# Moving the down-projection's weight buffers off a multiple of 256 bytes

### Which function is being tuned?

```
def swiglu(x, wgu, wd):
    gate, up = jnp.split(x @ wgu, 2, axis=-1)
    return (jax.nn.silu(gate) * up) @ wd

h = h + 0.5 * swiglu(rms_norm(h, ffn1_norm[i]), ffn1_wgu[i], ffn1_wd[i])
```

### What was edited?

New offsets of eight buffers.

Only offsets change, in `macaron_kernel`. No instruction is added, taken away or moved, no wait changes, and no size.

```
@@ -199,14 +199,14 @@
         t_hi = sb("t_hi", [P, 4, 4, HS], f32r, sh)
         t_lo = sb("t_lo", [P, 4, 4, HS], f32r, sh + 16 * K1)
         t_raw = sb("t_raw", [P, 4, 4, HS], f32, sh + 16 * K1)
-        wn_hi = sb("wn_hi", [P, 1536], f32r, sh + 32 * K1)
-        wn_lo = sb("wn_lo", [P, 1536], f32r, sh + 38 * K1)
-        hid_hi = sb("hid_hi", [P, 5, S], f32r, sh + 44 * K1)
-        hid_lo = sb("hid_lo", [P, 5, S], f32r, sh + 54 * K1)
-        n3_hi = sb("n3_hi", [P, 2048], f32r, sh + 64 * K1)
-        n3_lo = sb("n3_lo", [P, 2048], f32r, sh + 72 * K1)
+        wn_hi = sb("wn_hi", [P, 1536], f32r, sh + 52 * K1 + 64)
+        wn_lo = sb("wn_lo", [P, 1536], f32r, sh + 58 * K1 + 192)
+        hid_hi = sb("hid_hi", [P, 5, S], f32r, sh + 32 * K1)
+        hid_lo = sb("hid_lo", [P, 5, S], f32r, sh + 42 * K1)
+        n3_hi = sb("n3_hi", [P, 2048], f32r, sh + 64 * K1 + 256)
+        n3_lo = sb("n3_lo", [P, 2048], f32r, sh + 72 * K1 + 256)
         Gn = sb("Gn", [P, S], f32, sh + 83 * K1)
-        more_hi = sb("more_hi", [P, 2, 1536], f32r, sh + 64 * K1 + 64)
+        more_hi = sb("more_hi", [P, 2, 1536], f32r, sh + 64 * K1 + 192)
         more_lo = sb("more_lo", [P, 2, 1536], f32r, sh + 76 * K1 + 192)
         assert sh + 88 * K1 + 192 <= 229344, sh + 88 * K1
```

### Where does the old version spend its time?

How to read it: one execution, slowest core, us unless ns; L and a number is a source line. 1 busy time by engine, 2 the same in 40 slices (tenths; PEclk the granted TensorE clock), 3 DMA queues, 4 the chain that set the end, 5 groups by cost and what they waited for, 6 DMA issues and landing times.

```text
span 2098.5 us, 32639 instructions
## 1 busy us (share of the span) xinstructions
PE 2084.8 (99%) x13143; PEld 1867.3 (89%) x13143; DVE 1645.2 (78%) x2460; ACT 986.8 (47%) x1491; POOL 149.6 (7%) x114
## 2 busy tenths in 40 slices
PE   9999999999999999999999999999999999999998
PEld 7999998889888889999889999988898888999997
DVE  7998886658654789888799988766686458898885
ACT  6444444446433544444454444343464345444442
POOL 0000003100120300000110000030002111000001
PEclk9999999999999999999999999999999999999999
DMA  6333323323231343332233333243233224333321
GB/s 197 101 112 99 103 86 113 124 81 101 96 106 41 92 129 107 118 100 91 75 116 116 106 111 106 66 142 99 81 102 104 77 66 135 91 111 103 100 85 56
DMA packets 268018, 212.14 MB, mean 101 GB/s; under 512 B 7422, under 2 KB 234332, under 8 KB 267868
## 3 DMA queue, kind: packets, MB, share of 16 engines
q1 hardware_dynamic: 264608, 205.55, 31.5%
q10 hardware_dynamic: 3260, 4.51, 0.8%
HBM read 207.93 MB, written 2.10 MB: 100 GB/s over the span
## 4 chain that ended last, share of the span: by engine, by line
PE 98%; ACT 1%; issue 0%; DVE 0%; POOL 0%; POOLq 0%; DVEq 0%; ACTq 0%
PE ps L2004 21%; PE ps L2005 20%; PE ps L2006 20%; PE ps L2220 11%; PE ps L2222 11%; PE ps L2221 11%; PE ps L2493 1%; PE ps L2451 0%; PE ps L2371 0%; PE ps L2561 0%; PE ps L2298 0%; PE ps L2498 0%; PE ps L2025 0%; PE ps L2018 0%; PE ps L2047 0%
## 5 line engine op out<-in xcount | busy, mean ns | idle before, releaser
L2005 PE MATMUL ps<-hid_lo,wn_hi 128*128 128x512 f32 x640 | 251.7, 393 | 0.0
L2004 PE MATMUL ps<-hid_hi,wn_hi 128*128 128x512 f32 x640 | 251.5, 393 | 0.0
L2006 PE MATMUL ps<-hid_hi,wn_lo 128*128 128x512 f32 x640 | 249.0, 389 | 0.0
L1473 DVE SCALAR_TENSOR_TENSOR h<-ps,h 128x512 f32<-128x512 f32 x224 | 153.0, 685 | 31.3 <-PE ps L2006 31.0
L668 ACT ACTIVATE w_hi<-raw 128x2048 fp32r<-128x2048 f32 x61 | 116.8, 1915 | 123.6 <-PE ps L2006 91.4
L2220 PE MATMUL ps<-t_hi,form_hi 128*128 128x256 f32 x576 | 159.6, 277 | 0.0
L2222 PE MATMUL ps<-t_hi,form_lo 128*128 128x256 f32 x576 | 159.6, 277 | 0.0
L2220 PE MATMUL ps<-hn_hi,form_hi 128*128 128x256 f32 x576 | 159.5, 277 | 0.0
L2222 PE MATMUL ps<-hn_hi,form_lo 128*128 128x256 f32 x576 | 159.4, 277 | 0.0
L2222 PE MATMUL ps<-t_hi,more_lo 128*128 128x256 f32 x576 | 159.3, 277 | 0.0
L2221 PE MATMUL ps<-t_lo,form_hi 128*128 128x256 f32 x576 | 159.2, 276 | 0.0
(11 more groups left out here) (344 smaller groups left out, 5975.6 us busy)
## 6 DMA issues: line engine op xcount, KB each, us to landing
sraw<-in_ffn_wgu_dram SPq DMA_DIRECT2D x144, 512.0 KB, 4.9
raw<-in_ffn_wd_dram SPq DMA_DIRECT2D x48, 512.0 KB, 3.8
raw<-in_ffn_wd_dram SPq DMA_DIRECT2D x80, 256.0 KB, 4.1
raw<-in_w_in_dram SPq DMA_DIRECT2D x40, 512.0 KB, 4.4
raw<-in_cross_wkv_dram SPq DMA_DIRECT2D x32, 512.0 KB, 4.0
raw<-in_ffn_wgu_dram SPq DMA_DIRECT2D x30, 512.0 KB, 4.8
raw<-in_w_out_dram SPq DMA_DIRECT2D x16, 512.0 KB, 4.3
raw<-in_cross_wq_dram SPq DMA_DIRECT2D x16, 512.0 KB, 3.8
```

What stands on the lines that cost most here:

```text
L1473: dve.scalar_tensor_tensor(out=h[:, m, :], in0=ps[:, down_bank(c, m), :], scalar=0.5, in1=h[:, m, :], op0=ALU.mult, op1=ALU.add).then_inc( ...
L2004: pe.matmul(dst, a_hi, b_hi, start=start, stop=False)
L2005: pe.matmul(dst, a_hi, b_lo, start=False, stop=False)
L2006: return pe.matmul(dst, a_lo, b_hi, start=False, stop=stop)
```

### What were the times without the change?

| | us |
|---|---|
| median of three runs | 2100.57 |
| profiled execution, first to last instruction (its span) | 2098.5 |
| TensorE busy | 2084.8 |
| TensorE weight loads busy | 1867.3 |
| VectorE busy | 1645.2 |
| ScalarE busy | 986.8 |
| GpSimd busy | 149.6 |

### What did the forecast say?

TensorE was taken as the bound, through matmul start-to-start distances. Terms 4.6 + 10.2 - 0.7 + 0 = +14.1 us took the span from 2098.5 to 2112.6; the median's 2.1 more made 2114.7, stated as 2114, range 2099.5 to 2118.

### Did it help?

Change in run time: +0.37%.

The changed kernel takes 2108.82 us (median of 5 runs, 2107.45 to 2109.58) against 2100.57 us (5 runs, 2099.73 to 2101.61): slower, with a ratio of 1.0037 (95% interval 1.0026 to 1.0048). The forecast of 2114 us had the sign and the kind of cost right and was 5 us too high; the time lies inside the range.

The account below looks back on a forecast made before the run.

Parts of the forecast that it names:

- what costs nothing: `hid` and `n3` staying at multiples of 256, places at large, and the writers of moved buffers: 0 us.
- Second part: Wide down matmuls with `wn` at 64/192 and moving operand at 0 find no quiet step: +4.6 us.
- Third part: Short matmuls on `more`, `more_hi` moved from 64 to 192, never settle: 2592 matmuls, +10.2 us.
- The difference of the scores: Scores' stationary operand is 192 ahead of the moving one, as on `more` after the change; they take 118.1 ns each.
- The sign that I had named for this part: `t` and `hn` with `more` would show 281 ns instead of 276 to 278, and 118 ns in the timeline.
- rival one: `more` at 192/192 is as good as 64/192: 2102.1 to 2105.2 us, say 2103.5; chance 0.29.
- The last chunk on `more`: 144 wide matmuls there, with no alternation, become like those at 0/0: -0.7 us.
- fourth, the returns to `form`: Ways back from gaps to short matmuls on `form`, 144 returns: no change, bounds -3.3 and +3.7 us.
- Rival two: Gaps lose their cost as `wn` shares the short parts' phase, `more` harmless: -8.5 us, 2092.1 us; chance 0.12.
- rival three: Gaps are relieved, but `more` pays as forecast: +2.5 us, 2103.1 us; chance 0.08.
- Rival four: Throughout the kernel, addresses make no difference, or cancel: 2100.6 us; chance 0.06.

Follow-up runs that it names:

- e1: Buffers in the changed order, each at its old place modulo 256, against the kernel before: 2099.74 us, ratio 0.9999.
- e3: The kernel before with only `more_hi` moved, from 64 to 192 modulo 256: 2105.45 us, ratio 1.0026.
- e7: The kernel before with `form` and `more` at 0/0 modulo 256: 2134.47 us, ratio 1.0164.
- e6: Changed buffer order, `hid` and `wn` both at 128 modulo 256, `more` at 64/192, against the kernel before: 2093.85 us, ratio 0.9970.
- e5: Changed buffer order, `hid` and `wn` both at 64 modulo 256, `more` at 64/192, against the kernel before: 2100.35 us, ratio 1.0002.
- e10: Changed buffer order, `hid` and `wn` both at 192 modulo 256, `more` at 64/192, against the kernel before: 2108.35 us, ratio 1.0039.
- e11: Changed buffer order, `hid` and `wn` both at 96 modulo 256, `more` at 64/192, against the kernel before: 2107.26 us, ratio 1.0035.
- e12: Changed buffer order, `hid` and `wn` both at 160 modulo 256, `more` at 64/192, against the kernel before: 2105.28 us, ratio 1.0025.
- e8: The kernel before with `form` and `more` at 192/64 modulo 256 in place of 64/192: 2102.44 us, ratio 1.0010.

### Why was the prediction right, and where its sizes were off?

**What bounds the kernel, and what costs nothing.** Right. VectorE's busy time did not move, the stretch stayed TensorE's, and e1 puts the price of the new order at 0 within 2 us. The prediction had drawn from two rules of the Trainium skill ("SBUF — State Buffer", Who interferes with whom; "TensorE: Matmul & The Clock Gate", Step-by-step: what each phase is for) that addresses change nothing. That conclusion is refuted by e3 and e7: 5.4 and 34 us, for nothing but a stationary operand's place. The rules themselves are not tested here: no trace shows TensorE waiting for another engine, nor whether it is the read of the moving operand that is disturbed.

**Second part, `wn`, +4.6 us.** Right in kind and nearly in size: the sums give +3.5 us. The first chunk came out at 231.9 ns, where the last chunk on `more` had shown 231.7. Of the forecast's two parts, the 1.5 us on first and last chunks came as priced; the gaps cost about 2.0 us more in place of 3.1. They stand at 231.4 ns in the mean and not 231.7 (in gaps of nine the first matmul is still at the floor), and they had been losing more than I read from durations: the distances before give 5.7 us over the floor on `wn`, not 5.2. Likewise `form` lost 2.7 us and not 3.3, since two of its six groups stand at 159.2 us and not at 159.5 or 159.6.

**Third part, `more` at 192/192, +10.2 us.** This is the term that was mis-sized: 5.1 us. The difference of the scores was the right analogy for the stretches behind gaps, 117.9 ns against 118.1. It fails for the rest. I had multiplied by all 2592, as if offsets alone set the rate. They don't: the 12 matmuls of part 4 follow 24 on `form` 68 times, are in the quiet step when they begin, and stay (e3, and the profile after); those are 816 of the 2592. And of the 72 stretches of parts 5 and 6, the twelve behind gaps of three and three behind runs of eighteen are quiet too. What is left is 57 stretches of 24 and 4 of 12, 1416 matmuls by 4.5 ns, 6.4 us, less the 1.3 us that was lost before: 5.1 us. The count was off, not the price.

The sign that I had named for this part was a poor one. The expected 281 ns of duration were not seen (277 to 279), and `more` with `t`, at 277 to 278, would by that sign have spoken for rival one. The distances on `more` grew by 2.0 ns in the mean over all 2592, the durations of its six groups by 0 to 2, and only starts tell that it is 4.5 ns on some matmuls and nothing on the others.

**The last chunk on `more`, -0.7, and fourth, the returns to `form`, 0.** -0.2 and -0.6 us, inside their bounds, but not for the reasons given. The wide matmuls on `more` at 192/192 did not become like those at 0/0: the last chunk in the trace after stands at 229.1 ns in two feed-forwards and at 233.3 in another, never at 226.6. The returns to `form` cost 0.6 us more behind gaps of three and 1.2 us less behind the longer ones, so that 0 was near by luck.

Sum of the forecast +14.1; sum of the measured terms +7.8 us; span +6.6; median +8.25.

**The rivals.** The rivals' times, 2092.1 to 2105.2 us, all lie below what was measured. Rival one (`more` harmless) had the right point that 192/192 can be quiet, and is refuted as a whole by e3. Rival two was refuted for this change: wide matmuls behind a short part ran at the floor for their first one alone and then lost the step, 231.3 ns. That takes rival three's relief of the gaps away as well. Rival four (addresses make no difference) is out by e3 and e7. The idea of rival two is close to what e6 does: put the wide matmuls where the short ones' step is quiet for them too. Of the offsets tried it took equal ones of `hid` and `wn`, at 128, not the short ones' own.

**What stays open.** The reading of two streams that fall into step fits all fourteen traces, but it is argued, not shown: no run separates the memory's banks from TensorE's own read path. Nor do I have a rule from which the five results of e5, e6, e10, e11 and e12 could be worked out.

### What carries over to other kernels?

In a kernel bound by back-to-back float32r matmuls, compare start-to-start distances of matmuls of one shape by operand; if they differ, the begin of moving and stationary operand modulo 256 is a setting, worth here -6 to +34 us of 2100. Wide (512) matmuls settled at the floor where both operands had the same offset. Of the four pairs tried for the short (256) ones, with their moving operand at 0, hi at 64 and lo at 192 was best. What one kind needs is not to be copied to the other, and the way between two kinds has a price of its own that depends on where the pair lies, so measure the whole sequence.

### What did the runs show of the hardware that I had not expected?

- The rate of a matmul depended on what ran before it, for as long as the stretch lasted: the same 24 matmuls on `more` at 192/192, behind a gap of three, took 2.72 us with `wn` at 64/192 (after) and 2.82 us with `wn` at 0/0 (e3); with the short ones at 192/64 the same part took 2.85 us behind a gap of three and 2.73 us behind one of nine (e8).
- Moving both operands together by 32 bytes, from 128 to 160 or 96, cost 11 to 13 us, though the wide matmuls of the first chunk reach 226.7 ns at all five offsets tried.
- The difference of 0 that is quiet at 512 columns (226.7 ns) is the slowest at 256 columns (120.0 ns, e7).
